# Denominators of a chunked mLSTM formed from one array of GpSimd, three wide products for six

## The chip, the cores and the metric

The kernel runs on one core of one Trainium2 chip. The metric is the device time of one execution in microseconds (us), here the median over several runs. The engines work side by side: TensorE (PE in the profile, its weight loads PEld), VectorE (DVE), ScalarE (ACT), GpSimd (POOL) and SyncE (SP), which issues most of the DMA transfers. They wait for one another by semaphores alone.

## The reference, cut to what matters

A decoder layer is computed for a prompt of 1024 tokens and for 8 short sequences of 4 tokens. One of its mixers is an mLSTM with 6 heads of 64 channels. Its prompt is worked off in 16 chunks of 64 tokens, and a state (`cs`, a matrix, and `ns`, a vector for each head) goes from chunk to chunk:

```
s = einsum('bhik,bhjk->bhij', qc, kc) * exp(dc - mt[..., None])
num = w_inter[..., None] * einsum('bhck,bhkv->bhcv', qc, cs) + einsum('bhij,bhjv->bhiv', s, vc)
den = w_inter * einsum('bhck,bhk->bhc', qc, ns) + sum(s, axis=-1)
h = num / maximum(abs(den), exp(-mt))[..., None]
...
cs = a_end * cs + einsum('bhck,bhcv->bhkv', kc * wk, vc)
ns = a_end * ns + einsum('bhck,bhc->bhk', kc, wk)
```

The denominator `den` is the sum of two things for each token and head: the weighted query times the normaliser state `ns`, and the sum of the scores `s` over the tokens of the chunk.

## The kernel before

The program goes through stages that are parted by barriers. The chunk stage, from about 430 to 640 us of the profiled execution, holds the delta-rule heads and the mLSTM heads together. Each engine has its own instruction list, written out in full. The order comes from one list, `plan` (lines 1159 to 1179): eight full rounds, `it`, of two chunks each, `c0 = 2*it` and `c1 = 2*it+1`, and a ninth for the short sequences. In a round the delta rule's matrix inverse of both chunks goes through five levels, each a product X and a product P, and the other pieces are laid behind them by name. Every engine walks the same list by `follow` (line 1183) and runs the pieces it has a part in, in that order.

Pieces that matter here, for chunk c (each of three head pairs; a pair fills the 128 partitions, 64 for a head):

- E: DVE adds a mask to a log weight, ACT takes the exponential (`eL`), GpSimd forms `qw = q * weight` (line 1255). E(c) of GpSimd waits for `nd`, so that the buffer of chunk c-2 is free.
- M1: PE forms the scores (line 1377), DVE multiplies by `eL` into `sT` (line 1627). M1 of PE waits until ACT has taken numerator and denominator of the chunk before (`numo`, `deno`).
- M2: PE turns keys and values, DVE and ACT copy them into `kw` and `mvb`.
- M3: PE forms the numerator (two products for each pair and head, 64x64), then the denominators: for each pair one product of `CN[:, p, 64:70]` with `qw` and one of `headsum` with `sT`, each 128 rows by 6 columns against 64 columns, all six summed in one bank (lines 1401 and 1402), and signals `nd`. Then it waits for `mt` and forms the state update `kw` by `mvb` (signal `cnp`). ACT copies the numerator and takes the absolute denominator (lines 1522, 1523). DVE decays the state `CN` and adds the update (line 1636, signal `cnu`).
- D, RP: GpSimd forms `kbt` (line 1241), and `kbg` and `qe` (lines 1248, 1249). G and R of PE wait for them.
- R, V, O of the delta rule run one round behind.

`CN` holds 70 columns for each pair: 64 of the matrix and 6 for the normaliser, of which each head uses its own column in its own half of the partitions, since the last six columns of `mvb` are the constant `headsum`. A product with 32-bit numbers appears in the trace as two PE records.

GpSimd walks its list as D(n0), RP(s1), E(c1), D(n1), E(n0), RP(c0) in each round, where n0 and n1 are the chunks of the next round and s1 is the second chunk of the round before. SP's queue loads the rows of weights that are spread over the partitions (line 232), as buffers come free.

Of the kernel before, what the change touches and what calls it, by code (L numbers as in the profile page):

```python
# [12 lines left out]
P = 128  # L13
D = 1024
# [42 lines left out]
CC = {}  # L57
_n = 0
for _name, _w in (("ident", 128), ("ones", 128), ("heads", 128), ("colsel", 2 * 2 * 15), ("causal", 3 * 64),
                  ("causal4", 3 * 32), ("below", 6 * 64), ("above", 6 * 64), ("headsum", 3 * 6), ("seqs", DB), ("heads64", 6 * 64), ("spread6", 6 * 128), ("eye", 64)):  # L60
    CC[_name] = _n
    _n += _w
NCC = _n
# [48 lines left out]
def build(nc, t, o, upto=9):  # L112
    ctx = ExitStack()
    with ctx:
# [108 lines left out]
        def const(name, ap):  # L223
            w = ap.shape[1] if len(ap.shape) == 2 else int(np.prod(ap.shape[1:]))
            return t["cst"][:, CC[name]:CC[name] + w]
# [121 lines left out]
        with nc.Block() as block:  # L347
            @block.sync
            def _(sp_):
                sp_.dma_start(par[:, :], t["par"]).then_inc(sem("par_in"), 16)  # L350
                for b in range(NB):
                    sp_.dma_start(xv[:, :, blk(b)], t["xT"][:, :, blk(b)]).then_inc(sem(f"x{b}"), 16)
                    if b == 0:
                        sp_.dma_start(cst[:, :], t["cst"][:, 0:384]).then_inc(sem("cst_in"), 16)
                    if b < 2:
                        sp_.dma_start(ring[b], t["w_in"][b]).then_inc(sem(f"w{b}"), 16)
                for n in range(2, NT_IN):
                    if n >= 3:
                        sp_.wait_ge(sem("gemm"), turn(n - 3, 2) + 1)
                    sp_.dma_start(ring[n % 3], t["w_in"][n]).then_inc(sem(f"w{n % 3}"), 16)  # L360
                    if n == 13:
                        sp_.wait_ge(sem("r_act"), 12)
                        sp_.wait_ge(sem("r_dve"), 6)
                        for q, src in enumerate((rows[0:6, 0, :], rows[32:38, 0, :], rows[64:70, 0, :], rows[96:102, 0, :],
                                                 rows[0:6, 1, :], R6[5])):
                            sp_.dma_start(scr[q], src).then_inc(sem("scr_in"), 16)
                    if n == 14:
                        sp_.wait_ge(sem("hend_ready"), 1 + len(ROUND))
                        sp_.dma_start(w_glu, t["w_glu"].rearrange("n p c -> p n c")).then_inc(sem("glu_w"), 16)
                        sp_.dma_start(o["hend"], hend[:, :, :, :]).then_inc(sem("out_s"), 16)  # L370

                sp_.wait_ge(sem("conv_ready"), CONV)
                for name, ap in (("colsel", colsel), ("causal", causal), ("causal4", causal4)):
                    sp_.dma_start(ap, const(name, ap)).then_inc(sem("k_in"), 16)
                sp_.dma_start(mvb[:, :, CW:CNW], const("headsum", headsum).rearrange("p (n m) -> p n m", n=NP)).then_inc(sem("k_in"), 16)
                sp_.wait_ge(sem("silu_ready"), 2 * CONV)
                for name, ap in (("below", below), ("headsum", headsum), ("seqs", seqs)):
                    sp_.dma_start(ap, const(name, ap)).then_inc(sem("k_in"), 16)
                sp_.dma_start(eye, const("eye", eye)).then_inc(sem("eye_in"), 16)
                sp_.wait_ge(sem("gemm"), turn(24, 2) + 1)  # L380
                sp_.wait_ge(sem("scr_in"), 6 * 16)
                spread(sp_, bcG, "g", 0, 0)
                spread(sp_, bcB, "b", 1, 0)
                sp_.wait_ge(sem("mend_ready"), 1)
                sp_.dma_start(o["mend"], mend[0:6, :]).then_inc(sem("out_s"), 16)
                sp_.wait_ge(sem("cnew_ready"), CONV)
                sp_.dma_start(o["cnew"], cnew[:, :, :]).then_inc(sem("out_s"), 16)
                sp_.wait_ge(sem("out_s"), 48)
# [709 lines left out]
        vnm = room(DB * NP * CW).rearrange("p (b n m) -> p b n m", b=DB, n=NP)  # L1098
        mvm = room(DB * NP * CNW).rearrange("p (b n m) -> p b n m", b=DB, n=NP)
        MT, T_, U, kdec, vb = (mats(4) for _ in range(5))  # L1100
        X, kbg, qe, qw, Dm = (mats(2) for _ in range(5))
        kbt, aT = mats(6), mats(6)
        CN = ext[:, 384:594].rearrange("p (n m) -> p n m", n=NP)
        pools[4].at = NP * CNW
# [7 lines left out]
        for n in ("k_in eye_in dn_zero ml_zero g0 g1 b0 b1 e0 e1 m0 m1 i0 i1 "  # L1112
                  "colp col td ed kb gram mt t00 t01 tf0 tf1 ueye ui0 ui1 Xp0 Xp1 x0 x1 Pp0 Pp1 pd0 pd1 tok kv kq Rp r Vp vn dSp su oo "
                  "tl el qw mqk st tokm kw mvb nd cnp cnu numo deno st_out cols_zero "
                  "ld srp rtd o1 stp vnm mvm s_decay c_decay sdp sdu scp scu o2p o2 den_in den_max").split():
            sem(n)

        def W(c):
# [43 lines left out]
        for it in range(NC // 2 + 1):  # L1162
            c0, c1, n0, n1, s0, s1 = (2 * it + k for k in (0, 1, 2, 3, -2, -1))
            here = [c for c in (c0, c1) if c <= NSEQ]
            behind = {(1, "X"): [("D", n0), ("M1", c0)], (1, "P"): [("DX", n0), ("R", s0), ("G", n0)],
                      (2, "X"): [("M2", c0), ("RP", s1), ("E", c1)], (2, "P"): [("V", s0), ("EX", c1), ("T", n0)],
                      (3, "X"): [("K", c0), ("D", n1)], (3, "P"): [("O", s0), ("DX", n1), ("M3", c0)],
                      (4, "X"): [("R", s1)], (4, "P"): [("G", n1), ("M1", c1), ("M2", c1)],
                      (5, "X"): [("V", s1), ("E", n0), ("RP", c0)], (5, "P"): [("T", n1), ("EX", n0), ("K", c1), ("O", s1), ("M3", c1)]}
            for k in range(1, L + 1):  # L1170
                for name in "XP":
                    plan += [(name, c, k) for c in here if k <= levels(c)]
                    if name == "P":
                        plan += [("B", c, k) for c in here if k < levels(c)]
                    for f, c in behind[k, name]:
                        if 0 <= c <= NSEQ and not (f in ("R", "RP", "V", "O", "M3") and c == NSEQ):
                            plan.append((f, c))
                        if (f, c) in sample_parts:
                            plan.append(("SN", sample_parts.index((f, c))))

# [7 lines left out]
        with nc.Block() as block:  # L1188
# [44 lines left out]
            def _(pool):  # L1233
# [20 lines left out]
                        pool.wait_ge(sem("nd"), c - 1)  # L1254
                    pool.tensor_tensor(qw[c % 2][:, :, 0:W(c)], zml[:, 0:3, tokens(c)], bc(bcW, c), ALU.mult).then_inc(sem("qw"), 1)

                follow({"D": D_, "RP": R_, "E": E_})
                c = NSEQ
                pool.wait_ge(sem(f"e{(c // 2) % 2}"), 32 * (c // 4 + 1))
                pool.wait_ge(sem("kb"), c + 1)  # L1260
# [11 lines left out]
            def _(pe):  # L1272
# [114 lines left out]
                def M3_(c):  # L1387
# [8 lines left out]
                    for p in range(NP):  # L1396
                        a = ps[5][:, 192 + p * CW:192 + (p + 1) * CW]
                        each_head(a, p, CN, qw[c % 2][:, p, :], stop=False)
                        each_head(a, p, mvb, sT[:, p, :], start=False)
                    for p in range(NP):  # L1400
                        pe.matmul(ps[5][0:H, 384:448], CN[:, p, CW:CNW], qw[c % 2][:, p, :], start=(p == 0), stop=False)
                        ins = pe.matmul(ps[5][0:H, 384:448], headsum[:, p, :], sT[:, p, :], start=False, stop=(p == NP - 1))
                    ins.then_inc(sem("nd"), 1)

                    if c + 2 <= NSEQ:
                        pe.wait_ge(sem("mt"), c + 3)
                    triple(ps[2], kw, mvb, CNW).then_inc(sem("cnp"), 1)

                def SN_(p):
                    c = NSEQ  # L1410
# [131 lines left out]
            def _(dve):  # L1542
# [89 lines left out]

                def M3_(c):
                    dve.wait_ge(sem("cnp"), c + 1)
                    for p in range(NP):
                        ins = dve.scalar_tensor_tensor(CN[:, p, :], CN[:, p, :], bc_last(bcW, c, p), ps[2][:, p * CNW:(p + 1) * CNW],
                                                       ALU.mult, ALU.add)
                    ins.then_inc(sem("cnu"), 1)
# [203 lines left out]
        def banks_of(k):  # L1842
# [10 lines left out]

        again = ([f"wo{k}" for k in range(KT)] + [f"xr{k}" for k in range(NB)] + [f"wq{k}" for k in range(XH)] + [f"wx{k}" for k in range(XH)] + [f"kc{k}" for k in range(DB)] +
                 [f"vc{k}" for k in range(DB)] + [f"rw{k}" for k in range(8)] +
                 "slot_done act_read dve_read m_sum2 m_hi m_lo w_sum0 w_sum w_hi w_lo0 w_lo relu c11 c21_sum c21 c12 c22 x_diff x22_read".split())
        assert len(again) <= len(spare), (len(again), len(spare))
        sems.update(zip(again, spare))
        for n in ("hd_in cc_in m_sum split_go wo_hi wo_lo mix_hi mix_lo x_hi x_lo mem_in wk_in wv_in m_sq m_ps m_root m_h mix_sq mix_ss mix_v mix_root mix_r mix_g mix_bc mix_done dd_ready "
                  "mk_ps mk_out mv_ps mv_out mem_out gg ge n_sq n_sum n_ps n_root n_h v_step "  # L1860
                  "at_s at_max at_exp at_inv at_p at_tp at_t at_o at_out qm_zero qm_ready k_done sc_max sc_exp sc_inv sc_p sc_tp sc_t sv_zero sv_out sv_tp "
                  "v_done sc_out h_hi h_lo f_x f_sq f_sum f_sq2 f_sum2 f_ps f_root f_inv f_h y_out".split()):
            sem(n)

        def norm_bank(r, b):
# [1033 lines left out]
def constants():  # L2899
# [36 lines left out]
    for p in range(3):  # L2936
        each[np.arange(P), p, 2 * p + half] = 1
    put("headsum", each)
    by_row = np.zeros((P, 6, 64), np.float32)
    spread = np.zeros((64, 6, P), np.float32)  # L2940
    for j in range(6):
# [157 lines left out]
```

## Time and profile before

| | |
|---|---|
| runs shown | 1638.0, 1643.41, 1645.71 us, median 1643.41 us |
| profiled execution, its own time | 1635.86 us |
| its span, first to last instruction | 1634.0 us, mean granted TensorE clock 0.988 |
| busy in the span | PE 96%, PEld 87%, DVE 69%, ACT 42%, POOL 12% |
| PE, whole stage of chunks | 1.00 granted up to 620 us |

A busy share is that of the span. PE's matmuls overlap, each record is longer than its distance to the next, so that PE's cost is read from the starts of the records in the timeline and not from their durations. A wait is listed with the engine that ended it; "issue" is time in which the engine waited for nothing that the profile shows.

### The profile page before, as it was taken

How to read it: one execution, taken by the hardware profiler on the slowest of the kernel's cores; microseconds unless marked ns; L12 is line 12 of the kernel's file. 1: busy time of each engine (PE TensorE's matmuls, PEld its weight loads, DVE VectorE, ACT ScalarE, POOL GpSimd, SP SyncE). 2: the span in 40 equal slices, each digit the busy share in tenths (PEclk: the TensorE clock that was granted, in tenths of full speed). 3: DMA queues.
4: the chain of work that ended last, by engine and by line, in shares of the span. 5: the costliest groups of instructions: out<-in, count | busy, mean ns of one | idle time of the engine just before them, and what ended most of it. 6: DMA issues, size and time to landing. Idle time of an engine off the chain costs nothing.

```text
span 1634.0 us, 34730 instructions
## 1 busy us (share of the span) xinstructions
PE 1576.8 (96%) x14890; PEld 1427.5 (87%) x14890; DVE 1120.1 (69%) x1737; ACT 679.4 (42%) x1177; POOL 196.6 (12%) x164
## 2 busy tenths in 40 slices
PE   8999989999999998999999999999999999999996
PEld 5666668999988897599987689999999999999995
DVE  7738475653266666845623598986788678867889
ACT  4353455422244443212335435634463446345632
POOL 1020122343122210441200030000000000000000
PEclk9999999999999998999999999999999999999998
DMA  4110010111333214600133102020202020202003
GB/s 161 46 41 26 27 51 26 39 53 50 58 64 60 54 24 154 259 14 31 48 134 150 52 1 78 26 83 23 82 23 83 22 82 24 83 22 80 25 2 107
DMA packets 53289, 100.78 MB, mean 62 GB/s; under 512 B 7856, under 2 KB 34848, under 8 KB 52880
## 3 DMA queue, kind: packets, MB, share of 16 engines
q1 hardware_dynamic: 52032, 96.25, 18.7%
q0 software_dynamic: 1104, 2.32, 0.5%
q8 instruction: 118, 1.93, 0.5%
q14 instruction: 35, 0.29, 0.1%
HBM read 90.38 MB, written 7.58 MB: 60 GB/s over the span
## 4 chain that ended last, share of the span: by engine, by line
PE 55%; DVE 4%; ACT 1%; issue 1%; DVEq 0%; ACTq 0%
PE ps L2193 13%; PE ps L2195 13%; PE ps L2194 13%; PE ps L2027 4%; PE ps L2035 3%; PE ps L2033 3%; PE ps L2034 3%; PE ps L1998 1%; PE ps L2107 1%; PE ps L2068 1%; DVE regA L2864 1%; PE ps L2007 1%; DVE froot L2858 0%; DVE acc L2541 0%; PE ps L2095 0%
## 5 line engine op out<-in xcount | busy, mean ns | idle before, releaser
L2193 PE MATMUL ps<-v_hi,o_hi 128*128 128x264 f32 x1792 | 510.6, 285 | 3.1 <-issue 3.1
L2194 PE MATMUL ps<-v_lo,o_hi 128*128 128x264 f32 x1792 | 508.8, 284 | 0.0
L2195 PE MATMUL ps<-v_hi,o_lo 128*128 128x264 f32 x1792 | 508.6, 284 | 0.0
L2193 PEld LDWEIGHTS ps<-v_hi,o_hi 128*128 128x128 f32 x1792 | 336.8, 188 | 3.6 <-issue 3.3
L2195 PEld LDWEIGHTS ps<-v_hi,o_lo 128*128 128x128 f32 x1792 | 337.3, 188 | 0.0
L2194 PEld LDWEIGHTS ps<-v_lo,o_hi 128*128 128x128 f32 x1792 | 337.1, 188 | 0.3
L461 PE MATMUL ps<-regH,regW 128*128 128x352 f32 x528 | 164.0, 465 | 4.1 <-DVE regH L870 3.8
L461 PEld LDWEIGHTS ps<-regH,regW 128*128 128x128 f32 x528 | 99.2, 192 | 60.2 <-issue 6.6
L453 PE MATMUL ps<-regA_ra,more_ra 128*128 128x352 f32 x384 | 127.6, 332 | 0.2 <-DVE regH_ra L975 0.2
L455 PE MATMUL ps<-regA_ra,regW_ra 128*128 128x352 f32 x384 | 123.8, 322 | 0.0
L454 PE MATMUL ps<-regH_ra,more_ra 128*128 128x352 f32 x384 | 123.6, 322 | 0.0
L2749 DVE TENSOR_TENSOR o_lo<-raw,o_hi 128x1024 fp32r<-128x1024 f32 x64 | 76.5, 1221 | 36.0 <-ACT o_hi L2362 35.8
L2792 DVE TENSOR_TENSOR regA<-regA,ps 128x528 f32<-128x528 f32 x104 | 70.3, 700 | 42.5 <-PE ps L2195 42.5
L2362 ACT ACTIVATE o_hi<-raw 128x1024 fp32r<-128x1024 f32 x64 | 67.2, 1055 | 73.1 <-DVE raw L2766 60.0
L2362 ACT ACTIVATE o_hi<-regW 128x1024 fp32r<-128x1024 f32 x32 | 33.7, 1058 | 116.6 <-PE ps L2195 61.7
L453 PEld LDWEIGHTS ps<-regA_ra,more_ra 128*128 128x128 f32 x384 | 72.5, 189 | 1.7 <-issue 0.4
L454 PEld LDWEIGHTS ps<-regH_ra,more_ra 128*128 128x128 f32 x384 | 72.7, 189 | 1.3 <-issue 0.2
L455 PEld LDWEIGHTS ps<-regA_ra,regW_ra 128*128 128x128 f32 x384 | 72.5, 189 | 0.0
L981 DVE RECIPROCAL acc<-acc 128x352 f32<-128x352 f32 x18 | 42.3, 2352 | 43.8 <-ACT acc L686 43.5
L2569 DVE TENSOR_TENSOR regA<-ps,regA 128x352 f32<-128x352 f32 x48 | 25.1, 522 | 67.0 <-PE ps L2035 43.7
L2411 ACT ACTIVATE v_hi<-v_sum 128x1056 fp32r<-128x1056 f32 x38 | 41.4, 1089 | 69.1 <-DVE v_sum L2737 67.6
L651 ACT ACTIVATE feat<-ps 128x352 f32<-128x352 f32 x51 | 23.2, 460 | 104.7 <-PE ps L455 54.3
(499 smaller groups left out, 3068.5 us busy)
## 6 DMA issues: line engine op xcount, KB each, us to landing
raw<-w_ff_in SPq DMA_DIRECT2D x32, 512.0 KB, 3.8
regW<-w_in_in SPq DMA_DIRECT2D x27, 512.0 KB, 3.6
regW<-w_ff_in SPq DMA_DIRECT2D x24, 512.0 KB, 4.3
regA<-xT_in SPq DMA_DIRECT2D x6, 1408.0 KB, 14.9
regA<-scr SPq DMA_DIRECT2D x48, 96.0 KB, 3.6
feat<-cv_in SPq DMA_DIRECT2D x8, 512.0 KB, 15.5
regH<-ck_in SPq DMA_DIRECT2D x8, 512.0 KB, 7.0
ext<-w_ff_in SPq DMA_DIRECT2D x8, 512.0 KB, 4.9
```

The source lines that it names most:

```text
L453: pe.matmul(bank[:, 0:BW], hi, in_hi[:, k, blk(b)], start=(k == 0), stop=False)
L454: pe.matmul(bank[:, 0:BW], hi, in_lo[:, k, blk(b)], start=False, stop=False)
L455: ins = pe.matmul(bank[:, 0:BW], lo, in_hi[:, k, blk(b)], start=False, stop=(k == KT - 1))
L461: ins = pe.matmul(bank[:, 0:BW], ring[n % 3][:, k * P:(k + 1) * P], hv[:, k, blk(b)], start=(k == 0), stop=(k == KT - 1))
L2027: ins = pe.matmul(ps[i % 3][:, 0:BW], w[:, k * P:(k + 1) * P], rhs(k), start=(k == 0), stop=(k == kt - 1))
L2033: pe.matmul(bank[:, 0:BW], hi, x_hi, start=first, stop=False)
L2193: pe.matmul(bank, hi, x_hi, start=begins, stop=False, skip_group_check=over)
L2194: pe.matmul(bank, hi, x_lo, start=False, stop=False, skip_group_check=over)
L2195: ins = pe.matmul(bank, lo, x_hi, start=False, stop=(k == 3), skip_group_check=over)
L2362: act.activation(O_HI[h % 4], W_FROM[p][q], ACT.Copy).then_inc(sem("w_hi"), 1)
L2749: dve.tensor_tensor(O_LO[h % 4], W_FROM[n % PRODUCTS][q], O_HI[h % 4], ALU.subtract).then_inc(sem("w_lo"), 1)
L2792: dve.tensor_tensor(x_, x_, banks_of(k), ALU.subtract if p in (2, 5) else ALU.add).then_inc(sem("dve_read"), 1)
```

## The change

The six columns of `mvb` that feed the normaliser become the constant `pairs`: ones in columns 2p and 2p+1 for both halves of the partitions. With that, column 2p of pair p in `CN` holds the normaliser of either head, each in its own half. A new piece N, put into the list right behind M2 and run by GpSimd alone, forms `nw = qw * n + sT` in two steps of 128x192 elements; PE multiplies `headsum` with `nw`, three products where there were six. In M3 of PE the state update now comes ahead of the denominators, its wait for `mt` is moved with it, and a wait for `nw` stands ahead of the denominators. M3 of DVE, which overwrites `CN`, waits for `nw` too. `nw` has two buffers, 384 columns of room. The names of four semaphores of a later stage are moved to reused ones.

```diff
-        X, kbg, qe, qw, Dm = (mats(2) for _ in range(5))
+        X, kbg, qe, qw, Dm, nw = (mats(2) for _ in range(6))
...
+                        if f == "M2" and c < NSEQ:
+                            plan.append(("N", c))
...
-                follow({"D": D_, "RP": R_, "E": E_})
+                def N_(c):
+                    pool.wait_ge(sem("st"), c + 1)
+                    pool.wait_ge(sem("qw"), c + 1)
+                    pool.wait_ge(sem("cnu"), c) if c else pool.wait_ge(sem("ml_zero"), 1)
+                    if c >= 2:
+                        pool.wait_ge(sem("nd"), c - 1)
+                    n_ = CN.rearrange("p n m -> p (n m)")[:, CW:CW + 2 * (CNW + 2) + 1:CNW + 2]
+                    pool.tensor_tensor(nw[c % 2], qw[c % 2], n_.unsqueeze(2).to_broadcast([P, NP, CW]), ALU.mult).then_inc(sem("nq"), 1)
+                    pool.wait_ge(sem("nq"), c + 1)
+                    pool.tensor_tensor(nw[c % 2], nw[c % 2], sT, ALU.add).then_inc(sem("nw"), 1)
+
+                follow({"D": D_, "RP": R_, "E": E_, "N": N_})
...
+                    pe.wait_ge(sem("mt"), min(c + 3, NSEQ + 1))
+                    triple(ps[2], kw, mvb, CNW).then_inc(sem("cnp"), 1)
+                    pe.wait_ge(sem("nw"), c + 1)
                     for p in range(NP):
-                        pe.matmul(ps[5][0:H, 384:448], CN[:, p, CW:CNW], qw[c % 2][:, p, :], start=(p == 0), stop=False)
-                        ins = pe.matmul(ps[5][0:H, 384:448], headsum[:, p, :], sT[:, p, :], start=False, stop=(p == NP - 1))
+                        ins = pe.matmul(ps[5][0:H, 384:448], headsum[:, p, :], nw[c % 2][:, p, :], start=(p == 0), stop=(p == NP - 1))
                     ins.then_inc(sem("nd"), 1)
-
-                    if c + 2 <= NSEQ:
-                        pe.wait_ge(sem("mt"), c + 3)
-                    triple(ps[2], kw, mvb, CNW).then_inc(sem("cnp"), 1)
...
                 def M3_(c):
                     dve.wait_ge(sem("cnp"), c + 1)
+                    dve.wait_ge(sem("nw"), c + 1)
...
+    both = np.zeros((P, 3, H), np.float32)
+    for p in range(3):
+        both[:, p, 2 * p:2 * p + 2] = 1
+    put("pairs", both)
```

## Rows read from the trace of the kernel before

**Rows 1.** Windows of the chunk stage: length, busy time of each engine, granted clock.

```profile
core 0: us, PE busy (x) PEld busy (x) DVE busy (x) ACT busy (x) POOL busy (x), PEclk, DMA share, GB/s
500.00:520.00 20.00, 17.68 (x543) 16.86 (x540) 12.85 (x48) 7.77 (x28) 4.52 (x8) 1.00 0.39 74
580.00:600.00 20.00, 19.22 (x605) 18.39 (x602) 12.98 (x49) 9.41 (x34) 3.76 (x7) 1.00 0.12 20
```

**Rows 2.** Groups of instructions by line, 440 to 612 us: busy, mean ns.

```profile
L1401 PE MATMUL ps<-regH,ext 128*6 128x64 f32 x96 | 11.6, 219 | 0.0
```

**Rows 3.** Timeline, M3 of one chunk: start, duration, engine, line, operation.

```profile
513.76 0.87 PE L1278 MATMUL ps<-regH,ext 64*64 64x64 f32 x24
...
514.55 0.28 PE L1401 MATMUL ps<-regH,ext 128*6 128x64 f32 x2
...
515.11 0.28 PE L1402 MATMUL ps<-regH,acc 128*6 128x64 f32 x2
...
515.32 0.58 PE L1278 MATMUL ps<-ext,regH 64*64 64x70 f32 x12
...
515.74 0.86 PE L1278 MATMUL ps<-regH,regA 64*64 64x64 f32 x24
```

**Rows 4.** Waits of PE, 430 to 615 us: total, times, longest.

```profile
PE ps L1278 <- issue: 5.8, 7, 1.5
PE ps L1290 <- issue: 4.5, 7, 1.0
```

**Rows 5.** Timeline, SP's transfers and PE's stops; in brackets the idle time before.

```profile
494.16 0.69 PE L1278 MATMUL ps<-regA,regH 64*64 64x64 f32 x16 [0.56 <-issue]
...
501.14 5.09 SPq L232 DMA_DIRECT2D regA<-scr  x6
...
507.23 0.57 PE L1290 MATMUL ps<-cst,feat 64*64 64x64 f32 x13 [1.00 <-issue]
...
512.78 0.33 PE L1278 MATMUL ps<-more,regH 64*64 64x64 f32 x4 [1.29 <-issue]
```

**Rows 6.** DMA queue of instructions, 504 to 505 us: packets, MB, share.

```profile
q8 instruction: 1, 0.02, 6.2%
```

**Rows 7.** The same queue, 510.0 to 510.6 us.

```profile
q8 instruction: 1, 0.02, 9.9%
```

**Rows 8.** Timeline, scores of c1, then GpSimd and who follows it.

```profile
515.54 0.59 POOL L1255 TENSOR_TENSOR regH<-feat,regA 128x192 f32<-128x192 f32 x1 [12.37 <-PE ps L1402]
...
519.10 0.34 DVE L1627 TENSOR_TENSOR regH<-ps,regH 128x192 f32<-128x192 f32 x1
...
523.63 0.28 PE L1401 MATMUL ps<-regH,ext 128*6 128x64 f32 x2
...
526.56 0.52 PE L1278 MATMUL ps<-regH 64*64 64x64 f32 x12
...
526.91 0.33 PE L1314 MATMUL ps<-feat 64*64 64x64 f32 x4
```

**Rows 9.** GpSimd's lines: duration ns min/median/max, starts, forms.

```profile
L1249 POOL TENSOR_TENSOR regH<-feat,regA x16: 587/592/599, 450.8 to 610.0; 128x192 f32<-128x192 f32 x16
L1269 POOL TENSOR_TENSOR regA<-regA x1: 2805/2805/2805, 625.2 to 625.2; 128x1536 f32<-128x1536 f32 x1
```

**Rows 10.** Timeline, M3 of c1 into the next round: ACT and PE.

```profile
501.91 0.33 ACT L1522 ACTIVATE feat<-ps 128x192 f32<-128x192 f32 x1 [1.14 <-PE ps L1402]
...
502.23 0.88 PE L1278 MATMUL ps<-regH,regA 64*64 64x64 f32 x24
502.27 0.21 ACT L1523 ACTIVATE rows<-ps 6x64 f32<-6x64 f32 x1
...
502.92 0.54 PE L1377 MATMUL ps<-feat 64*64 64x64 f32 x12
```

**Rows 11.** Timeline, a DVE operation of two SBUF inputs beside one of GpSimd.

```profile
502.57 0.60 POOL L1241 TENSOR_TENSOR regH<-feat,regW 128x192 f32<-128x192 f32 x1
...
503.04 0.35 DVE L1562 TENSOR_TENSOR regH<-regW,ext 128x192 f32<-128x192 f32 x1
```

More of the change, by code:

```diff
@@ L59 @@
 for _name, _w in (("ident", 128), ("ones", 128), ("heads", 128), ("colsel", 2 * 2 * 15), ("causal", 3 * 64),
-                  ("causal4", 3 * 32), ("below", 6 * 64), ("above", 6 * 64), ("headsum", 3 * 6), ("seqs", DB), ("heads64", 6 * 64), ("spread6", 6 * 128), ("eye", 64)):
+                  ("causal4", 3 * 32), ("below", 6 * 64), ("above", 6 * 64), ("headsum", 3 * 6), ("seqs", DB), ("heads64", 6 * 64), ("spread6", 6 * 128), ("eye", 64), ("pairs", 3 * 6)):
     CC[_name] = _n
@@ L374, in _ @@
                     sp_.dma_start(ap, const(name, ap)).then_inc(sem("k_in"), 16)
-                sp_.dma_start(mvb[:, :, CW:CNW], const("headsum", headsum).rearrange("p (n m) -> p n m", n=NP)).then_inc(sem("k_in"), 16)
+                sp_.dma_start(mvb[:, :, CW:CNW], const("pairs", headsum).rearrange("p (n m) -> p n m", n=NP)).then_inc(sem("k_in"), 16)
                 sp_.wait_ge(sem("silu_ready"), 2 * CONV)
@@ L1114, in build @@
                   "tl el qw mqk st tokm kw mvb nd cnp cnu numo deno st_out cols_zero "
-                  "ld srp rtd o1 stp vnm mvm s_decay c_decay sdp sdu scp scu o2p o2 den_in den_max").split():
+                  "ld srp rtd o1 stp vnm mvm nw nq s_decay c_decay sdp sdu scp scu o2p o2 den_in den_max").split():
             sem(n)
@@ L1855, in build @@
                  [f"vc{k}" for k in range(DB)] + [f"rw{k}" for k in range(8)] +
-                 "slot_done act_read dve_read m_sum2 m_hi m_lo w_sum0 w_sum w_hi w_lo0 w_lo relu c11 c21_sum c21 c12 c22 x_diff x22_read".split())
+                 "slot_done act_read dve_read m_sum2 m_hi m_lo w_sum0 w_sum w_hi w_lo0 w_lo relu c11 c21_sum c21 c12 c22 x_diff x22_read f_root f_inv f_h y_out".split())
         assert len(again) <= len(spare), (len(again), len(spare))
@@ L1861, in build @@
                   "at_s at_max at_exp at_inv at_p at_tp at_t at_o at_out qm_zero qm_ready k_done sc_max sc_exp sc_inv sc_p sc_tp sc_t sv_zero sv_out sv_tp "
-                  "v_done sc_out h_hi h_lo f_x f_sq f_sum f_sq2 f_sum2 f_ps f_root f_inv f_h y_out".split()):
+                  "v_done sc_out h_hi h_lo f_x f_sq f_sum f_sq2 f_sum2 f_ps".split()):
             sem(n)
```

## The prediction

> **What bounds the kernel now.** I read the windows of the chunk stage first, since all of the edit lies there. In a stretch with little DMA traffic PE is busy for 19.22 of 20 us at the full granted clock, DVE for 13 and GpSimd for under 4; in a stretch with much traffic PE falls to 17.68 [rows 1]. So the stage is paced by PE's instruction list, and PE has holes only where DMA is dense. The list of waits says what the holes are: of all PE waits in the stage the two largest are "issue", 5.8 and 4.5 us over 14 times [rows 4], in which no other engine is late. The waits for ACT, DVE and GpSimd are shorter. One round shows where the holes lie: SP issues six spread transfers from 501.14 on, for 5.09 us; PE stands still for 1.00 us until 507.23 and for 1.29 us until 512.78 [rows 5]. The queue that carries instructions moved one packet of about 16 KB between 504 and 505 us and the next between 510.0 and 510.6 [rows 6, 7], each 2 to 3 us before the end of a hole. I read the holes as PE running out of instructions, whose fetch is slowed by SP's traffic. That is an inference from position, not a row.
>
> **The change part by part.**
>
> *Three wide products fewer (the gain).* By the groups, lines 1401 and 1402 are alike, and the first has 96 records and 11.6 us [rows 2], but these durations overlap: each record lasts 219 ns. The timeline gives the price. The first wide pair of records starts at 514.55 and the sixth at 515.11, so five pairs in 0.56 us, 0.112 us for one product (two records of 56 ns). Then the state update starts at 515.32, which is 0.77 us after the first, so that 0.77 - 6 x 0.112 = 0.10 us goes to the change back to 64-row products. The numerator's 24 records from 513.76 take 0.79 up to the first wide one, where X's 24 records from 502.23 run in 0.69 us up to the next piece, so another 0.10 [rows 3, 10]. The new order has numerator, update, wide products, next X: one change to 128 rows and one back, as now. It saves 3 x 0.112 = 0.34 us in each of 16 chunks, 5.4 us of PE's list. I don't believe more than that from this part.
>
> *Two GpSimd operations more for each chunk.* Their shape, 128x192, stands in the trace: 592 ns [rows 9]. One of them reads its second input by broadcast, with one value for 64 elements. A broadcast operation of 1536 elements took 2805 ns, 1.83 ns an element [rows 9]; a slope of 1.83 over 192 elements and the rest as fixed cost gives 0.59 us again, so the form is not dear. With a wait between the two I take 1.3 us for N, with bounds of 1.2 (two plain operations) and 2.0 (each held up once by a DVE operation of 0.35 us). It lies beside PE's work. N(c1) is the tight one. DVE ends the scores at 519.44, N would end near 520.8, and the wide products of c1 begin at 523.63 [rows 8]. Minus the 0.34 us that c0 saved, some 2.5 us are spare.
>
> *What queues behind N on GpSimd.* N(c1) waits for the scores, and E(n0), RP(c0) and D(n0) stand behind it. Today they run from 515.54 to 517.8, long ahead of need. They would run from 520.8: E until 521.4, RP until 522.6, D until 523.2. R of PE, which needs RP, starts at 526.56, and G, which needs D, at 526.91 [rows 8]. Some 3.5 us are spare, less 0.7 for the PE work saved ahead of them. N(c0) comes after M1(c0) of DVE, and delays RP(s1), E(c1) and D(n1) by some 4 us, to about 5 us into a round that begins near 502.2. Their readers on PE (R(s1), M3(c1) and G(n1)) stand behind M3(c0) in the list, which starts at 513.76 [rows 3]. SP's wait for `kb` (line 1199) stands behind one for `td`, which DVE gives for D(n1) only on the third level, so no transfer should start later. Cost of all this: zero, as long as N stays under about 3.5 us.
>
> *The update ahead of the denominators.* `cnp` comes 0.7 us earlier, and with it DVE's update of `CN`; the next G and M3 wait for that, but neither waits today, so nothing is gained. The wait for `mt` asks for a `gram` that DVE has read a level or more before: free. `nd` comes last. The six wide records end as late after the numerator as now: before 0.77 us of wide work, after 0.36 us of update and 0.43 us of three wide products with their change. So ACT takes numerator and denominator no earlier, while X of the next round starts 0.34 us sooner. M1 of the next chunk waits for `deno`: ACT ends at 502.48, PE starts M1 at 502.92 [rows 10]. Of 0.44 us of slack 0.34 is used up, and 0.1 is left for the semaphore's way. The bounds of this edge are 0 and 0.1 us for each of eight rounds; I take 0.
>
> *DVE beside a busier GpSimd.* DVE's addition with two SBUF inputs started while GpSimd was 0.47 us into its operation; it took 0.35 us [rows 11], as alone. So I cost N's neighbours at nothing. The Trainium skill speaks against this part: by "SBUF — State Buffer", section "Who interferes with whom", a DVE instruction with two SBUF inputs and a GpSimd instruction that reads SBUF exclude each other, and the second waits for the first to end. The row overlaps by 0.13 us only and shows no such wait. By that rule one DVE addition a round (line 1621, beside N(c1)) would be late by up to 0.6 us, and its reader is ACT's exponential for the next round, 5 us off, so the sum stays.
>
> *How much of 5.4 us arrives.* Here is the choice. The holes of PE end when instructions arrive. The six transfers that slow the fetch start at 501.14, released by the delta rule's state and thus ahead of M3(c1). If the hole at 507.23 ends by them alone, the 0.34 us saved in M3(c1) only lengthens the hole: seven rounds have one, 2.4 us lost. If the holes travel with PE, nothing is lost. Of the seven holes on line 1278 [rows 4] three lie behind M3(c0), in other rounds, one of them the 0.56 us before 494.16 [rows 5]; they may take 0.34 us each, 1.0 us. Ends: 5.4 and 2.0 us; I take 3.5, near the middle, since no row tells the two apart.
>
> *The rest.* The list loses 12 of PE's some 640 records and loads for a chunk; later stages move by the same 3.5 us. The constant is loaded in place of another of the same size; buffers and semaphore names cost no time.
>
> **The sum.** The profiled execution took 1635.86 us, 1.9 more than its span: 1635.9 - 3.5 = 1632.4. The runs shown have a median of 1643.41, 7.5 above the profiled one, and would give 1639.9; the mean of all four, 1640.7, gives 1637.2. I take 1639 for the median of new runs. About 0.5% (8 us) is what a measurement of this kernel can tell from no change, and the whole gain is 0.2 to 0.33%.
>
> **The rivals.**
>
> 1. *All of it arrives.* The holes keep their length and travel with PE; 5.4 us, time 1637. For it: the first hole's fetch is asked for before or about when M3(c1) ends. Against it: the packets and SP's traffic coincide. The Trainium skill's "Runtime: NRT & Kernel Launch", section "Instruction fetch mechanics", holds that the fetch is mostly hidden behind the pace of issue; by that rule the holes would be something else and this rival would hold.
> 2. *The holes shrink as well.* Fewer records mean fewer packets, and the packets fall on other places of the round. A quarter of 10.3 us less makes 8 us in all, 1634. Nothing but their spread (0.56 to 1.5 us in the rows shown) speaks for it [rows 4, 5].
> 3. *Fetch takes all.* Holes lengthen by what is saved in nearly every chunk, under 2.0 us is left, the lower end above: 1642.
> 4. *Slower: GpSimd's queue blocks PE.* Place: N(c1), which holds up PE's wide products, and behind it RP and D, which hold up R and G. It decides from N longer than some 3 us, about 2.5 times my price. At twice that point (6 us) the wide products would start 2 us late and R about 1 us more in each of eight rounds: 24 us less 4, but the holes would cover a part; I put it at +10, 1653. Against it stand the sixteen operations of line 1249, all within 587 to 599 ns [rows 9].
> 5. *The change doesn't do what it says*: the wide products are fewer, but each is dearer, or a change of shape costs more behind the update than behind the numerator (0.1 us now). Three more such changes a round eat the gain: 1643.
>
> **How the numbers follow.** Forecast (3.5 us, 1639) 0.46; rival 1 0.24; rival 2 0.10; rival 3 0.09; rival 4 0.06; rival 5 0.05. The range leaves out rival 4 and the outer half of rival 2; runs of the kernel spread over 10 us, so a median may lie 4 us off: from 1637 - 5 = 1632 to 1642 + 3 = 1645. Faster by over 0.5% means under 1635.2: most of rival 2 (0.08) and the lower edge of rival 1 and the forecast by the spread of runs (0.11), 0.19. Slower by as much means over 1651.6: rival 4 and a disturbed median, 0.07. The rest, 0.74, lies within.
>
> **What would show it.** Line 1402's successor alone has 96 records, 56 ns apart, with the update ahead of them; the distance from the numerator's first record to the next X falls from 1.98 to 1.64 us. GpSimd's busy time rises by 16 x 1.2 = 19 us. PE shows no wait for N, RP or D. M1 behind M3(c1) shows a wait for ACT under 0.1 us. PE's "issue" waits grow from 10.3 us to about 12; at 10.3 rival 1 is right, near 15 rival 3. The stage ends 3.5 us sooner and nothing changes behind it. A wait of PE for GpSimd, or a wide product dearer than 0.112 us, would make the forecast wrong.

## The result and the profile after

The changed kernel took 1626.77 us (median of 4 runs, 1623.07 to 1631.47) against 1644.18 us (4 runs, 1638.0 to 1645.71): ratio 0.9913, 95% interval 0.9885 to 0.994, or 14 us less (the two medians lie 17 us apart). Measured again beside the kernel before it was 0.9938 (0.992 to 0.9957), 10 us less. The forecast was 1639 with a range from 1632: the sign was right, the size too small by three to four times, and faster by over 0.5% had been given 0.19.

Runs of one kernel spread over some 10 us, and most of that goes with the mean granted clock of TensorE over the whole execution, 0.978 to 0.989 here: in the four groups of runs of the kernel before (85 in all), a run is 0.8 to 1.2 us longer for each 0.001 less. In the experiments below the mean clock of a kernel differs by 0.002 at most from that of the kernel before run beside it, so up to some 2 us of a difference can be the clock.

The page of the profile after, its own time 1626.05 us: span and busy engines.

```profile
span 1624.2 us, 34620 instructions
...
PE 1572.2 (97%) x14794; PEld 1423.8 (88%) x14794; DVE 1121.7 (69%) x1737; ACT 678.5 (42%) x1177; POOL 214.9 (13%) x196
```

The span is 9.8 us shorter than before. PE has 96 records fewer, as counted, and GpSimd 18.3 us more, where 19 had been forecast. A window of the stage with much DMA traffic, columns as in [rows 1]:

```profile
500.00:520.00 20.00, 19.36 (x602) 18.54 (x596) 14.16 (x51) 9.05 (x33) 6.88 (x12) 1.00 0.38 75
```

Where DMA is dense PE was busy for 17.68 of 20 us and is now busy for 19.36, with 602 records in place of 543 [rows 1]. So it isn't mainly that PE has less to do: it stands still less. The waits of PE from 430 to 615 us show it (total, times, longest):

```profile
PE ps L1303 <- issue: 1.9, 2, 1.4
PE ps L1291 <- DVE regH L1585: 1.8, 4, 1.1
...
PE ps L1291 <- issue: 1.2, 2, 0.9
...
PE ps L1390 <- issue: 0.5, 1, 0.5
PE ps L1327 <- POOL regH L1243: 0.3, 1, 0.3
```

"Issue" fell from 10.3 us [rows 4] to 3.6. The new entry for DVE is in large part another such hole: its longest, 1.1 us, ends at a border of packets (see below). For N, RP or the other late pieces of GpSimd PE never waits; the 0.3 us is the wait for D at the start of the stage, 0.5 us before. One M3 in the timeline of after:

```profile
497.80 0.33 PE L1291 MATMUL ps<-regH,ext 64*64 64x64 f32 x4
...
498.50 0.58 PE L1291 MATMUL ps<-ext,regH 64*64 64x70 f32 x12
...
499.02 0.50 PE L1417 MATMUL ps<-regH,acc 128*6 128x64 f32 x6
...
499.45 0.91 PE L1291 MATMUL ps<-regH,regA 64*64 64x64 f32 x24
```

From the numerator's first record to the next X it takes 499.45 - 497.80 = 1.65 us; it was 1.98 [rows 3] and 1.64 had been forecast. The part of the sum that is PE's work was right to a hundredth.

### The profile page after: what moved, and what is told of

Read it like the earlier page. It is cut to its first block, busy times and chain, and to the rows that moved or that the text cites. A ratio compares the mean times of both kernels' runs of the same rounds, so it can differ in the third digit from the quotient of the medians.

```text
span 1624.2 us, 34620 instructions
## 1 busy us (share of the span) xinstructions
PE 1572.2 (97%) x14794; PEld 1423.8 (88%) x14794; DVE 1121.7 (69%) x1737; ACT 678.5 (42%) x1177; POOL 214.9 (13%) x196
## 4 chain that ended last, share of the span: by engine, by line
PE 55%; DVE 4%; ACT 1%; issue 1%; DVEq 0%; ACTq 0%
PE ps L2205 13%; PE ps L2207 13%; PE ps L2206 13%; PE ps L2039 4%; PE ps L2047 3%; PE ps L2045 3%; PE ps L2046 3%; PE ps L2119 1%; PE ps L2010 1%; PE ps L2080 1%; DVE regA L2876 1%; PE ps L2019 1%; DVE froot L2870 0%; DVE acc L2553 0%; PE ps L2107 0%
## 5 line engine op out<-in xcount | busy, mean ns | idle before, releaser
L2205 PE MATMUL ps<-v_hi,o_hi 128*128 128x264 f32 x1792 | 510.6, 285 | 3.1 <-issue 3.1
```

The source lines that it names most:

```text
L2205: pe.matmul(bank, hi, x_hi, start=begins, stop=False, skip_group_check=over)
```

## What the holes are

The trace has the start of every record of PE and of every packet of the instruction queue. If PE's loads, matmuls and semaphore instructions are numbered from 0 in order of their starts, all 14 "issue" waits of the kernel before [rows 4] end at a record with number 193 + 256k, and so do those of after. Each packet of that queue holds 16 KB. In the kernel before, in each of the 17 holes of 0.2 us and more at such a border, PE goes on 1.2 to 1.6 us after the end of a packet; where there is no hole, 1.3 to 3.0 us have passed since then. The packet starts 0.6 to 1.5 us after PE has crossed the border before where DMA is quiet, and 2.4 to 3.5 us after it ahead of the holes over 1 us. A stretch of 256 records takes PE 3.6 to 4.5 us without its hole. I read this so: PE asks for a packet when it enters the one before, has one packet's time to wait for it, and stops when DMA traffic holds it up. The Trainium skill ("Runtime: NRT & Kernel Launch", section "Instruction fetch mechanics") gives the 256 and the 16 KB, and the trace agrees; it calls the cost mostly hidden, and here it is 5 to 13 us of a stage of some 205.

Three theories followed. Theory 1: the sum of the holes hangs on where the borders fall against SP's bursts, and the change, with 12 records fewer for a chunk, moves the borders through three quarters of a packet over the stage. Theory 2: the earlier state update lets SP's burst start earlier. I had written that nothing is gained by it and had passed over line 1207, where SP waits for `cnu`. The burst does get shorter:

```profile
498.75 3.86 SPq L232 DMA_DIRECT2D regA<-scr  x6
...
513.66 0.50 PE L1390 MATMUL ps<-feat 64*64 64x64 f32 x10 [0.54 <-issue]
```

3.86 us against 5.09 [rows 5], and the holes are fewer in this round. Theory 3: N itself costs or frees time.

## The experiments

**One part undone or added.** x_old_order puts the denominators ahead of the update again:

```diff
-                    pe.wait_ge(sem("mt"), min(c + 3, NSEQ + 1))
-                    triple(ps[2], kw, mvb, CNW).then_inc(sem("cnp"), 1)
                     pe.wait_ge(sem("nw"), c + 1)
                     ... # three products, nd
+                    pe.wait_ge(sem("mt"), min(c + 3, NSEQ + 1))
+                    triple(ps[2], kw, mvb, CNW).then_inc(sem("cnp"), 1)
```

> The changed kernel with one part undone: the three denominators again ahead of the state update, so that the update and DVE's decay of the state come 0.43 us later. Theory 1 (the holes in PE's list sit at every 256th PE instruction, where the next packet of instructions must have landed, and 12 fewer instructions for a chunk move these places against SP's transfers): the instruction count is that of the changed kernel, so the holes stay as there, 3 to 6 us of issue waits of PE, and the time stays at 1623 to 1632 us. Theory 2 (the earlier state update lets SP's spread transfers start earlier and so end their hold on the instruction queue): about half of the gain beyond the 5.4 us of saved PE work goes, 1632 to 1638 us.

Measured: 0.9945 (0.9926 to 0.9963), 1633.57 us. That lies in the range of theory 2, and the holes didn't stay as theory 1 had said: the waits of PE from 430 to 625 us have 10.0 us of "issue", most of it in one entry, and holes of 13.4 us by the count used for the table below (7.5 and 9.8 in two executions of the changed kernel).

```profile
PE ps L1291 <- issue: 7.3, 10, 1.3
```

Two things weaken this. The nine runs had a mean granted clock of 0.982 against 0.984 for the kernel before beside them, so some 2 us of their time is the clock; and a second run at the 0.985 of the profiled one took 1628.01 us where that took 1634.41, so the profile shows a long execution. x_late_sp leaves PE's list alone and holds SP back:

```diff
                             q.wait_ge(sem("cnu"), 2 * it)
+                            q.wait_ge(sem("x0"), ev(2 * it, 1))
                         spread(q, bcM, "m", 3, it + 1)
```

> The changed kernel with one wait more on SP's queue: the four later spread transfers of a burst wait for the first X copy of the round, so that they start as late after the round's numerator as they did before the change. Theory 1: holes only differ a little, 1623 to 1632 us. Theory 2: the holes come back, issue waits of PE 8 to 11 us, time 1633 to 1640 us.

Measured: 0.9939 (0.9918 to 0.996), 1632.34 us, with 5.9 us of issue waits, between what the two theories had asked for. The four later transfers of a burst start 2.8 us after the round's numerator; it was 3.0 before, 2.3 in the changed kernel and 2.7 in x_old_order. So SP's start alone doesn't bring the holes back, and what brought them back in the profile of x_old_order stays open. By their ratios both kernels lie a little above the changed one, with intervals that overlap its own. The order may be worth up to some 3 us; these runs don't tell that from nothing.

x_n_unused has N and its waits, and one wait more of DVE for N ahead of the scores, but PE's list, the order and the constant of before:

> The kernel before with GpSimd's new piece added, its result unused: PE's list is that of before, six wide products ahead of the update. Theories 1 and 2 both: holes and time as before, 1641 to 1647 us, issue waits of PE near 10 us. Theory 3 (the new piece or its collisions with DVE cost or free time by themselves): off by more than 4 us either way.

Measured: 0.9986 (0.9971 to 1.0002). N by itself costs nothing that can be measured, and theory 3 falls. The issue waits of its one profile are 13.0 us, above the 10 expected: one execution is a loose measure of them. Its two operations took 511 and 591 ns (medians in the profile of after), 1.2 us from start to end; 1.3 had been priced.

**The borders moved.** The same few lines were put ahead of PE's first wait for the constants, with m = 16, 32, 48 or 64; each tiny product is four PE records, so that all later records move by 64, 128, 192 or 256 places, and nothing else changes:

```diff
+                for k in range(32):
+                    pe.matmul(ps[7][0:6, 0:6], par[:, 0:6], par[:, 0:6], start=True, stop=True)
                 pe.wait_ge(sem("cst_in"), 16)
```

> The changed kernel with 32 tiny products more at the very start of PE's list, where PE waits for the first loads: all later instructions move by 128 places, half of a packet of 256. Theory 1: holes sit at other places of each round and their sum differs by 2 us or more from that of the changed kernel, time 1621 to 1640 us. Theory 2: holes depend on SP alone, their sum stays within 1.5 us and the time within 3 us of the changed kernel (1624 to 1630 us).

> The kernel before with 32 tiny products more at the start of PE's list: all later instructions move by 128 places against the packets of 256. Theory 1 (holes sit at packet borders, and what they cost hangs on where these fall against SP's transfers): the time moves by 3 us or more, to either side, and the holes sit elsewhere in the round. Theory 2 (SP's timing alone): within 2 us of the kernel before.

> The changed kernel once more, beside the others on the same chip. Both theories: 13 to 15 us under the kernel before, ratio 0.991 to 0.993. If the ratio comes out above 0.9945, the first four runs were a lucky draw, and the state update's place is worth nothing.

> The kernel before with 16 tiny products more at PE's start: later instructions move by 64 places of 256. Theory 1 (holes hang on the place of the packet borders): one more value of the kernel before, anywhere from 1629 to 1646 us; over the four placements 0, 64, 128 and 192 the mean of the kernel before minus the mean of the changed one is the saved PE work, 5.4 us within 2.5. Theory 2 (the change removes holes by itself, apart from placement): at each placement the changed kernel is faster by 8 us or more, save the one already seen.

> The changed kernel moved by 64 places. Theory 1: 1622 to 1640 us, its difference to the kernel before at this placement may be of either sign; the mean difference over four placements is 5.4 us within 2.5. Theory 2: 8 us or more under the kernel before at the same placement.

> The kernel before moved by 192 places. Theory 1: 1629 to 1646 us, see the placement at 64. Theory 2: as the kernel before, 1640 us or more.

> The changed kernel moved by 192 places. Theory 1: 1622 to 1640 us, mean difference over the four placements 5.4 us within 2.5. Theory 2: 8 us or more under the kernel before at the same placement.

> The kernel before with 64 tiny products more at PE's start, which moves later instructions by a whole packet of 256. Theory 1 (place of the packet borders): the borders fall where they fell, so the time comes back to that of the kernel before, ratio 0.998 to 1.003, though shifts of 64, 128 and 192 gave 0.994 to 0.996. Rival (the added products do good by themselves, as by the clock or an earlier start): 0.994 to 0.996 again.

Measured, each as a ratio to the kernel before (unmoved) run beside it, with its interval. "Holes" is worked out from the starts in one profile each: at each border in the stage, the distance to the record before less 0.06 us, where over 0.1.

| moved by | before: ratio | holes, us | changed: ratio | holes, us |
|---|---|---|---|---|
| 0 | 1 | 13.4 | 0.9913 (0.9885 to 0.994), 0.9938 (0.992 to 0.9957) | 7.5, 9.8 |
| 64 | 0.9959 (0.9937 to 0.9981) | 11.5 | 0.9948 (0.9927 to 0.9969) | 12.3 |
| 128 | 0.994 (0.9918 to 0.9962) | 4.9 | 0.9962 (0.9943 to 0.9981) | 12.8 |
| 192 | 0.9956 (0.994 to 0.9973) | 8.6 | 0.995 (0.9926 to 0.9975) | 10.7 |
| 256 | 1.0009 (0.9994 to 1.0025) | 13.5 | | |

The second measurement of the changed kernel, 0.9938, lies just above the 0.991 to 0.993 that had been named for it.

The kernel before, moved by half a packet, is as fast as the changed kernel (0.994 and 0.9913 to 0.9938), with nothing of the change in it. Moved by a whole packet it is back where it was. That settles it for theory 1 on its main point: the added products do nothing by themselves, and the place of the borders is worth up to 10 us. Theory 2 had asked for 8 us or more at each placement; at 64, 128 and 192 the change gains 2, -4 and 1 us. The holes of a single profile follow the times only loosely. The waits of PE tell the same. First the kernel before moved by 128, then by 256, then the changed kernel moved by 128:

```profile
PE ps L1292 <- issue: 2.2, 6, 0.8
...
PE ps L1280 <- issue: 0.2, 1, 0.2
```

```profile
PE ps L1280 <- issue: 6.1, 7, 1.2
PE ps L1292 <- issue: 4.7, 6, 1.0
```

```profile
PE ps L1293 <- issue: 7.9, 12, 1.1
...
PE ps L1305 <- issue: 1.9, 2, 1.6
```

2.4, 10.8 and 9.8 us, against 10.3 for the kernel before [rows 4]. At this placement the change even turns from a gain into a loss of some 3.6 us by the medians of the ratios (0.9962 against 0.994; the intervals overlap).

**The traffic thinned or moved.** x_thin_before and x_thin_after load three of the five spread arrays into 8 of 64 partitions from the second pair of chunks on:

```diff
+                n = 8 if j >= 2 and name in "bei" else 64
-                q.dma_start(tile[j % 2][64 * h:64 * h + 64, :, 0:w], src.unsqueeze(0).to_broadcast([64, NP, w]))\
+                q.dma_start(tile[j % 2][64 * h:64 * h + n, :, 0:w], src.unsqueeze(0).to_broadcast([n, NP, w]))\
```

> The kernel before with less DMA traffic: from the second pair of chunks on, three of the five spread arrays (beta, decay and state weights) are loaded into 8 of 64 partitions only, the rest keeps older values; all waits and instructions stay. Theory 1: packets of instructions arrive in time, PE's issue waits fall from 10 us to under 5, time 1632 to 1637 us. Theory 2 (late start of the bursts, not their amount): waits stay at 8 us or more, 1640 us or more.

> The changed kernel with the same thinner traffic (three of the five spread arrays into 8 of 64 partitions from the second pair on). Theory 1: with few holes left in either kernel the change is worth the 5.4 us of PE work alone: 4 to 7 us under the thin kernel before, 1626 to 1632 us. Theory 2 (the new order frees more than that by itself): 9 us or more under it.

Measured: 0.9949 (0.9929 to 0.9968) and 0.9902 (0.9882 to 0.9922). The DMA queue of the program (packets, MB, share) from 440 to 612 us in the kernel before, then in x_thin_before, followed by that kernel's waits of PE:

```profile
q1 hardware_dynamic: 17196, 8.58, 28.7%
```

```profile
q1 hardware_dynamic: 10599, 5.68, 18.4%
...
PE ps L1279 <- issue: 2.1, 4, 0.8
...
PE ps L1291 <- issue: 0.7, 2, 0.4
```

With 38% fewer packets the issue waits fall from 10.3 to 2.8 us, with the borders unmoved: SP's traffic is what makes the packets late. The thin pair differ by 0.0047, 7.7 us, a little above the 4 to 7 that theory 1 named; the mean granted clock of x_thin_after, 0.985 against 0.984, is worth some 1.5 us of it. Its profile still has 4.5 us of issue waits.

x_ld_quiet_before and x_ld_quiet_after move the four pairs of `dma_start` for the sample states (lines 1213 to 1216) up, ahead of SP's wait for `su`:

> The kernel before with the loads of the sample states (two of some 200 KB in each of rounds 2 to 5) moved on SP's queue from behind the burst of six spread transfers to behind the next four, where no other transfer follows for some 5 us. Theory 1, the state loads are what holds up the packet of the second hole of a round: the four holes of 0.8 to 1.7 us ahead of O(s0) go, 3 to 5 us less, 1637 to 1640 us. Theory 1 with the spread transfers alone to blame: within 2 us of the kernel before.

> The changed kernel with the loads of the sample states moved in the same way. If the state loads hold up packets: 2 to 4 us under the changed kernel, 1625 to 1628 us. If the spread transfers alone do: within 2 us of it, 1629 to 1631 us.

Measured: 0.9993 (0.9974 to 1.0012) and 0.993 (0.9905 to 0.9954), each the same as without the move. The issue waits are 8.4 us in the first (10.3 before) and 9.8 in the second (3.6 and 5.5 in the changed kernel).

By the times alone the spread transfers would be to blame, but the trace says otherwise. In the kernel before, the second hole of rounds 2 to 5 lasts 1.64, 1.45, 0.72 and 1.33 us (by starts). With the loads moved, these four are 0.0, 0.35, 0.17 and 0.23 us. Four others, where the loads now lie, grew: 0.61, 0.21, 0 and 0.10 us became 0.88, 1.31, 1.13 and 1.19. In the second of these the loads are issued from 496.37 on and are under way until 502.0; PE crossed the border before at 496.8, and the packet starts only at 499.56:

```profile
496.37 0.60 SPq L1203 DMA_DIRECT2D regA<-dn_s_in  x1
...
501.87 0.50 PE L1278 MATMUL ps<-regH,regA 64*64 64x64 f32 x10 [1.15 <-issue]
```

So these holes travel with the state loads, and nothing is gained because they come up again elsewhere. In x_thin_before, where the state loads stay and the spread transfers are thinned, 2.5 of the 4.1 us of holes that are left are those same four. Both kinds of transfer hold up packets.

## Why the prediction was right or wrong

*What bounds the kernel: right.* PE's list with holes of instructions. The inference from position was true, and could have been made stronger: the borders could have been counted in the trace of before.

*Three wide products fewer: right.* 0.34 us for a chunk was priced, and the timeline gives 0.33. If the holes are taken out of the stage (from its first product to the first ACT operation of the next), 195.0, 196.3, 195.0 and 195.3 us are left in the kernel before at its four placements, and 190.9 (mean of two), 193.5, 193.9 and 189.3 in the changed one: 3.5 us less in the mean. But the granted clock isn't the same in them. Near the end of the stage each profiled execution has a stretch of 7 to 14 us at 0.50, the lower level of 1.2 GHz (625.5 to 635.7 us before, 608.7 to 622.3 us after), and some have another, of 3 us, near its start. If half of the length of these stretches is taken out too, 189.9, 189.3, 189.8 and 190.2 us are left before and 185.8 (mean of two), 186.6, 185.4 and 184.2 after: 4.3 us less. That is most of the 5.4 us. Where the rest goes isn't shown.

*N, and what queues behind it: right.* No wait of PE for N, RP or D. M1 behind the last M3 waited 0.25 us for `deno`, a little more than the 0.1 allowed. The step by which the price of the broadcast form was confirmed was no check, since its fixed cost was set so that the sum came to the 0.59 us of a plain operation; the form took 0.511.

*DVE beside GpSimd: the step was wrong, the sum was not hurt.* I had priced the neighbours as undisturbed by a row that overlaps for 0.13 us [rows 11]. In after:

```profile
504.10 0.58 POOL L1243 TENSOR_TENSOR regH<-feat,regW 128x192 f32<-128x192 f32 x1
504.31 0.59 DVE L1632 TENSOR_TENSOR more<-regA,ext 128x192 f32<-128x192 f32 x1
```

```profile
L1632 DVE TENSOR_TENSOR more<-regA,ext x17: 348/415/602, 439.0 to 594.6; 128x192 f32<-128x192 f32 x16, 128x96 f32<-128x96 f32 x1
```

The DVE addition with two SBUF inputs takes 0.59 us beside a GpSimd operation, up to 0.602 where 0.35 is undisturbed, while the longest was 0.357 before. That there is contention agrees with "SBUF — State Buffer", section "Who interferes with whom", in the Trainium skill, which I had set aside. A full wait isn't shown: the addition ended 0.22 us after the GpSimd operation, less than the 0.35 it takes alone. PE has no wait for it in the list above.

*The update ahead of the denominators: a wait overlooked.* SP waits for `cnu`; its burst is shorter now. The burst doesn't start ahead of M3(c1) either, as I had read it: M3(c1) starts at 500.2 us, the burst at 501.14, and its last four transfers wait for M3(c1)'s update. What the order is worth stays open, between nothing and some 3 us.

*Rival 5's price: a wrong sum.* Three more changes of shape of 0.1 us in a round make 2.4 us over eight rounds, and don't eat a gain of 5.4. The change of shape cost no more than forecast (1.65 us against 1.64).

*How much of 5.4 us arrives: the step that failed.* I asked how much of the gain the holes would swallow, and took their places as given. But a change of the number of instructions moves each later border. I had forecast that the issue waits grow to 12 us; they fell to 3.6 and 5.5. The holes fell by 4 to 6 us in the two profiles of after, on top of the saved work. Rival 2 had this mechanism in one sentence, with a chance of 0.10 and a bound of "a quarter" that no row bore. The bound lay in the rows: the holes are 10.3 us [rows 4], so they could fall by as much, and the range should have reached to 1644 - 5.4 - 10.3, about 1628 (1625 with the 13.4 us that the starts give), and with a worse placement above the time of before.

Averaged over four placements the kernel before stands at (1 + 0.9959 + 0.994 + 0.9956)/4 = 0.9964 and the changed one, with 0.9926 as the mean of its two values, at (0.9926 + 0.9948 + 0.9962 + 0.995)/4 = 0.9947. The difference, 0.0017, is 2.9 us; with intervals of about 0.002 on each value its own is some 2 us to either side. The 3.5 us that I forecast are within that of the mean over placements, but so are 1 and 5. Theory 1's own figure for this mean, 5.4 within 2.5, is met only at its edge. In the mean of the table the holes are longer after the change (11.1 us, taking 8.7 for the unmoved one) than before (9.6), so on average some of the saved work seems to be swallowed, as I had reasoned. The measured 10 to 14 us are that plus luck: the unmoved kernel before has the worst of its four placements and the changed one the best of its own.

## What to carry to other kernels

Before a gain of a few us in a PE-bound stretch is credited to an edit, number PE's records, semaphore instructions included, and see whether "issue" holes sit at every 256th; if they do, measure both kernels at several placements, since a few dead products at the start show what the placement alone is worth. An edit that changes the number of instructions changes the placement of all later ones; bound its effect by the sum of the holes, in both directions. What shortened the holes here without moving a border was less DMA traffic beside PE (38% fewer packets and 34% fewer bytes; the runs don't part the two). Moving a load only moved the holes.

## What the hardware showed that I had not expected

- PE seems to have one packet of 256 instructions of lead, not more: 17 holes in the kernel before, each ending 1.2 to 1.6 us after a packet's end. Beside dense transfers a packet starts up to 3.5 us after PE crosses the border before, where it is 0.6 to 1.5 us otherwise.
- 128 dead places among some 30,000 records of PE change the time of the kernel before by 0.6%, 256 by 0.09% (interval across zero).
- The loads of the sample states (four pairs of 192 and 210 KB) hold up instruction packets wherever they are put: the holes moved with them.
- A GpSimd product whose second input is one value for 64 elements took 511 ns, less than the 592 of a plain one [rows 9].
